# Differential attention on one core: the y transpose moved ahead of the difference's transposes in four steps of each head

### What does this kernel compute?

```python
def block(args):
    q_blk, i = args
    sc = jnp.einsum('bhcqd,bhckd->bhcqk', q_blk, kt).astype(jnp.float32)
    sc = jnp.where(causal, sc, -jnp.inf)
    p = jax.nn.softmax(sc, axis=-1)
    p_diff = p[:, :, 0] - lam * p[:, :, 1]
    return jnp.einsum('bhqk,bhkv->bhqv', p_diff.astype(vt.dtype), vt)

o = lax.map(block, (qb, jnp.arange(nb)))
o = rms_norm(o, subln_g) * (1.0 - lambda_init)
```

### What was edited?

In steps 1 to 4 of a head (in the first head in step 4 alone, as the earlier ones have no y there), the y transpose is issued directly after the scores and ahead of the difference's transposes. ScalarE's copy of its high part and VectorE's low part move ahead of those of the difference in the same way. In steps 0 and 5 to 7 the order stays. The count by which the weighted values wait for their bank takes the moved transpose in. In the diff, the first hunk is ScalarE's program, the second VectorE's, the third TensorE's.

```diff
@@ -1101,6 +1101,9 @@
             def step_of(par, i, lag=0, first=False, last=False):
+                y_first = not lag and 1 <= i <= 4 and not (first and i < 4)
+                if y_first:
+                    y_hi(par if i >= 4 else 1 - par, (i - 4) % TT)
                 if lag < 2 and not (first and i < 1):
...
-                if not (first and i < 4):
+                if not y_first and not (first and i < 4):
                     y_hi(par if i >= 4 else 1 - par, (i - 4) % TT)
@@ -1687,6 +1690,9 @@
                 if lag < 4 and not (first and i < 3):
                     y_of((i - 3) % TT)
+                y_first = not lag and 1 <= i <= 4 and not (first and i < 4)
+                if y_first:
+                    y_lo(par if i >= 4 else 1 - par, (i - 4) % TT)
                 if lag < 2 and not (first and i < 1):
...
-                if not (first and i < 4):
+                if not y_first and not (first and i < 4):
                     y_lo(par if i >= 4 else 1 - par, (i - 4) % TT)
@@ -2472,14 +2478,18 @@
                 newer = (0, 0)
+
+                y_first = 1 <= i <= 4 and not (first and i < 4)
+                if y_first:
+                    y_transposed((i - 4) % TT)
                 if not (first and i < 1):
                     before = (i - 1) % TT
                     diff_transposed(before)
-                    newer = (1, before // 4)
+                    newer = (1, before // 4 + y_first)
...
-                if not (first and i < 4):
+                if not y_first and not (first and i < 4):
                     y_transposed((i - 4) % TT)
```

### Where does the old version spend its time?

How to read it: one execution, slowest core, us unless ns; L and a number is a source line. 1 busy time by engine, 2 the same in 40 slices (tenths; PEclk the granted TensorE clock), 3 DMA queues, 4 the chain that set the end, 5 groups by cost and what they waited for, 6 DMA issues and landing times.

```text
span 1771.9 us, 25048 instructions
## 1 busy us (share of the span) xinstructions
PE 1761.2 (99%) x8509; PEld 1456.7 (82%) x8509; DVE 1145.9 (65%) x1851; ACT 735.2 (41%) x1478; POOL 253.0 (14%) x559
## 2 busy tenths in 40 slices
PE   9999999999999999999999999999999999999998
PEld 7888888888888888888888888888888888888886
DVE  5328989899885764441465655776665655567676
ACT  5316666666743333442231123343333333344553
POOL 3221222222120001112100102101010100000011
PEclk9999999999999999999999999999999999999999
DMA  7321222222132213327735712223322322673443
GB/s 243 142 84 49 72 73 71 72 71 72 58 144 90 77 65 106 120 82 256 244 107 166 249 60 95 95 95 121 111 104 101 121 89 90 233 282 95 147 143 126
DMA packets 139115, 213.69 MB, mean 121 GB/s; under 512 B 7618, under 2 KB 95170, under 8 KB 138003
## 3 DMA queue, kind: packets, MB, share of 16 engines
q1 hardware_dynamic: 110240, 108.54, 19.4%
q0 software_dynamic: 28784, 104.04, 16.0%
q10 hardware_dynamic: 2, 0.00, 0.0%
HBM read 150.17 MB, written 62.39 MB: 120 GB/s over the span
## 4 chain that ended last, share of the span: by engine, by line
PE 97%; DVE 1%; issue 0%; ACT 0%; DMA 0%; POOL 0%; DVEq 0%; POOLq 0%; ACTq 0%
PE ps L2331 27%; PE ps L2665 22%; PE ps L2531 16%; PE ps L2721 12%; PE ps L2415 11%; PE ps L2431 3%; PE ps L2339 3%; PE ps L2453 2%; PE ps L2455 1%; DVE neg_max L1663 0%; DMA x_tile<-in_x_dram 0%; DVE ring L1550 0%; DVE pt L1550 0%; DVE ps L1660 0%; DVE diff L1653 0%
## 5 line engine op out<-in xcount | busy, mean ns | idle before, releaser
L2721 PE MATMUL ps<-d_op 128*128 128x512 f32 x924 | 210.3, 389 | 0.1
L2721 PEld LDWEIGHTS ps<-d_op 128*128 128x128 f32 x924 | 173.3, 188 | 36.8 <-DVE d_op L1550 0.5
L2665 PE MATMUL ps<-s_op,t_op_T 128*128 128x512 f32 x720 | 169.9, 389 | 0.0
L2415 PE MATMUL ps<-xn,ring 128*128 128x512 f32 x672 | 167.0, 398 | 0.0
L2665 PEld LDWEIGHTS ps<-s_op,t_op_T 128*128 128x128 f32 x720 | 135.1, 188 | 28.1
L2415 PEld LDWEIGHTS ps<-xn,ring 128*128 128x128 f32 x672 | 122.5, 188 | 24.7 <-issue 0.2
L2531 PE MATMUL ps<-s_op,x_op_T 128*128 128x512 f32 x540 | 127.4, 389 | 0.0
L2531 PEld LDWEIGHTS ps<-s_op,x_op_T 128*128 128x128 f32 x540 | 101.4, 188 | 21.0
L2665 PE MATMUL ps<-hn,t_op_B 128*128 128x512 f32 x480 | 115.1, 389 | 0.0
L2665 PEld LDWEIGHTS ps<-hn,t_op_B 128*128 128x128 f32 x480 | 90.1, 188 | 18.7
L1072 ACT ACTIVATE e_t<-ps,neg_max 128x256 f32<-128x256 f32 (+7 forms) x128 | 94.1, 740 | 16.6 <-DVE neg_max L1663 15.1
(11 more groups left out here) (270 smaller groups left out, 3395.3 us busy)
## 6 DMA issues: line engine op xcount, KB each, us to landing
pair<-in_w_gate_up_dram SPq DMA_DIRECT2D x20, 1024.0 KB, 5.3
rf_pieces<-s_scratch SPq DMA_DIRECT2D x74, 256.0 KB, 2.6
x_pair<-in_w_in_dram SPq DMA_DIRECT2D x15, 1024.0 KB, 6.3
raw<-in_w_in_dram SPq DMA_DIRECT2D x28, 512.0 KB, 4.0
s_scratch<-gated_ff POOLq DMA_DIRECT2D x40, 256.0 KB, 2.5
gate_in<-gate_scratch POOLq DMA_DIRECT2D x18, 512.0 KB, 3.6
v_scratch<-v_out POOLq DMA_DIRECT2D x32, 256.0 KB, 2.6
vh<-v_scratch POOLq DMA_DIRECT2D x16, 512.0 KB, 5.3
```

What stands on the lines that cost most here:

```text
L2415: last = pe.matmul(ps[:, proj_bank(first, half), :], proj_weights(which, par, a)[:, P * k:P * (k + 1)], xn[:, b, k, HALF * half:HALF * (ha ...
L2665: last = pe.matmul(ps[:, bank, :], t_op[name][:, a, k, :], block(b, k), start=opens and (k, a, b) == (0, HH, HH), stop=(k, a, b) == (3, LL ...
L2721: last = pe.matmul(ps[:, DOWN_BANKS[product][i], :], d_op[:, g % 4, a, P * i:P * (i + 1)], d_op[:, g % 4, 2 + b, :], start=opens and (a, b ...
```

### What were the times without the change?

| | |
|---|---|
| time, median of 3 runs (lowest to highest) | 1774.13 us (1773.9 to 1774.43) |
| time of the profiled execution | 1773.49 us |
| span of the profiled execution | 1771.9 us |
| TensorE matmuls busy | 1761.2 us (99%) |
| VectorE busy | 1145.9 us (65%) |
| ScalarE busy | 735.2 us (41%) |
| chain that ended last | TensorE 97%, VectorE 1% |
| granted TensorE clock | 0.999 of full speed |

### What happened to the run time?

Run time stayed within half a per cent, up by 0.18%.

The changed kernel took 1777.32 us (median of 22 runs, 1776.58 to 1777.83) against 1774.19 us before, measured beside it: 3.1 us longer, ratio 1.0018 with a 95% interval of 1.0012 to 1.0024. Its profiled execution had a span of 1775.2 us against 1771.9 us.

The account below looks back on a forecast made before the run. The prediction took TensorE, busy for 99% of the span, as the bound: 1774.1 us plus 0.9 us for y's place in 22 steps plus 2.5 us for the second step in seven heads gave 1777.5 us, range 1774.8 to 1779.8.

Parts of the forecast that it names:

- the cost of y's new place: TensorE, 22 steps: moving y saves 0.06 us and adds 0.10 us, net 0.04 us slower each, 0.9 us in all.
- The second step's bank: Second step, seven heads: moved y waits for VectorE to free its PSUM bank; step 0.36 us longer, 2.5 us in all.
- the signal: Second step: after VectorE frees the bank, TensorE's y transpose starts about 0.08 us later, an estimate.
- The added part: After the scores on TensorE: one more transpose ahead of the difference's transposes adds an estimated 0.10 us per step.
- The saved part: End of a step on TensorE: taking y away saves only 0.06 us, as the pause before the scores stays.
- 0.22 us as the distance without a y: Last weighted-values matmul to scores on TensorE: 0.47 us less 0.25 us waiting for the exponentials, so 0.22 us.
- The differences still arrive in time: Third to fifth steps: VectorE and ScalarE only reorder the same work, one y exchanged for another, so differences are not late.

### Why the time came out as forecast, and where the reasons failed

The prediction said 1777.5 us, and the kernel took 1777.32 us against 1774.19 us before. That it came so near is luck: the sum met the time, but the cost of y's new place (0.9 us) had the wrong sign, the wait in the fifth step (1.7 us) had no term, and the two errors cancelled. The main cause of the measured loss is that TensorE waits for VectorE at two places, in the second step of seven heads (2.1 us together) and in the fifth step of six (1.7 us), against 0.6 us gained elsewhere.

- **The second step's bank: right, and a little too large.** The prediction said that the moved y must wait until VectorE has taken the low part of the first step's y out of the same PSUM bank, 0.24 us plus 0.08 us for the signal, and that with 0.04 us for the place the step grows by 0.36 us, 2.5 us in seven heads. The transposed y started 0.85 us after the scores instead of 0.55, a wait of 0.30 us: the signal took 0.06 us, not the 0.08 estimated. The step grew by 0.28 to 0.34 us, 2.1 us in seven heads. With that one y in a bank of its own the kernel took 1774.97 us and the step 5.46 to 5.54 us instead of 5.76 to 6.00.
- **Why the whole bank must be waited for.** The two y use the same 128 columns of the bank. Other columns of it would not help by the Trainium skill, page "PSUM — Partial Sum Buffer", section "PSUM bank collisions raise a hardware error": two engines may not access one bank and quadrant of partitions at once, whatever the columns. No run here shows a collision; the run with another bank shows only that the wait goes with the bank.
- **The cost of the place: wrong, in sign.** The prediction took 0.06 us as saved at the step's end and 0.10 us as added after the scores, 0.04 us net in each step, 0.9 us in all. The added part was right: from the scores to the projection it is 1.02 us instead of 0.92 in the third step and 1.30 instead of 1.20 in the fourth. The saved part was not. From the last weighted-values matmul to the next scores it was 0.28 us with a y between them and is 0.15 us without (412.55 to 412.70), so 0.13 us is saved, and the third and fourth steps got 0.05 and 0.02 us shorter. The failed step was to take 0.22 us as the distance without a y. It was read off a boundary of the first head, as 0.47 us less the idle time of 0.25 us which the row gave to the exponentials. What is left by that subtraction is the row's own 0.22 us for the last matmul, a modelled end, and no pause. The wait was longer than the idle time shown.
- **What the pause in front of the scores is.** The scores start 0.15 us after the last weighted-values matmul, where y started 0.06 us after the same matmul. The scores use 64 rows of the array and the others all 128. The Trainium skill, page "TensorEngine Tiling (Array Packing)", section "Key Properties", says that changing the tiling mode drains TensorE. By that rule one such pause stays on either side of the scores whatever the order. The traces fit it: in front of the scores some pause is left when y is gone, and behind the scores of the third step the first transpose starts 0.72 us after them in both kernels, the difference's in the one and y's in the other. No run takes the change of mode away, so the cause of the pause is not shown.
- **"The differences still arrive in time": wrong, and the larger miss.** The prediction said that each difference (of the two softmaxes, made by VectorE and transposed by TensorE) had only exchanged one y for another in VectorE's work ahead of it. In six heads the difference used in the fifth step was ready 1.41 to 1.46 us after the scores began instead of 1.00 to 1.07, and the step grew by about 0.3 us. The work was exchanged, but not the time. VectorE adds up a block's weighted values, and can make y of them only when GpSimd's scale has come; that is 2.16 to 2.22 us later in the third step, whatever VectorE does in between. Taking y's low part out of that stretch won nothing (VectorE's idle time ahead of making y rose from 0.29 to 0.49 us), while putting it behind made the third step's chain 0.20 us longer. In the fourth step the same move cost only 0.02 us, as the kernel before had waited there for ScalarE's exponentials (their last sum was ready at 409.75 us, and VectorE went on at 409.78). Over both steps the chain to the difference is 9.48 us instead of 9.27. The other 0.20 us is TensorE's own gain, which brought the scores sooner to a difference that came no sooner. With y's low part ahead of the making of y, in that idle time, the kernel took 1774.93 us and the fifth step 5.24 to 5.31 us instead of 5.65 to 5.70.
- **Which wait ended last in the fifth step.** It was not the difference's but the one for the projection's bank, freed by VectorE right after the difference. The projection started 0.06 us after that release, and 0.05 us after it already before the change. So VectorE had no slack there, and that stood in the trace of before.
- **The two together.** With both edits, the second step's y in its own bank and y's low part in the idle time, the kernel took 1772.32 us, 5.0 us less than the changed kernel and 1.8 us less than the one before (ratio 0.9991, 0.9982 to 1.0). Part of that is VectorE's: in the six heads in which the fifth step paid it took 5.25 to 5.34 us, where the kernel before the change had needed 5.34 to 5.43.

### What carries over to other kernels?

Where work changes its place in a pipelined loop, the step at which the old order hands over to the new one has the shortest time to free a shared buffer: price that step by itself. An operation taken out from ahead of one that waits for a third engine saved nothing here. Put behind it, it cost 0.20 us in the step without another wait and 0.02 us where there was one; put into the wait, it cost nothing. And before a saving on the bounding engine is counted, look in each step for the release that it follows by a few hundredths of a microsecond: there the other engine sets the pace already.

### What did the runs show that was not expected?

- A wait of 0.30 us on TensorE was paid in full in the second step. With the new order only from the third step on, the wait stood in the third step, at 0.37 us, and was given back in full by the fifth step (5.25 us instead of 5.65 to 5.70): the kernel took 1774.81 us. It delayed TensorE, while VectorE's chain to the fifth step's difference stayed at 9.48 us, so the difference was in time. Where a wait falls, against the point at which VectorE picks up TensorE's results, decided whether it cost anything.
- The idle time that a TensorE row names is no full measure of its wait: 0.23 us stood in the row of the second step's y, where the distances showed 0.30 us; and in the fifth step two waits of 0.20 us and about 0.16 us left no mark in TensorE's matmul rows at all.
- TensorE started 0.05 to 0.06 us after the end of the VectorE instruction that it waited for, in the second, third and fifth steps alike.
